# Expert lists kept in DRAM, y scattered by token and choice, and one bias product per expert

**Trace summary.** How to read it: one execution, slowest core, us unless ns; L and a number is a source line. 1 busy time by engine, 2 the same in 40 slices (tenths; PEclk the granted TensorE clock), 3 DMA queues, 4 the chain that set the end, 5 groups by cost and what they waited for, 6 DMA issues and landing times. The chain is left out here.

```text
span 2659.7 us, 55822 instructions
## 1 busy us (share of the span) xinstructions
PE 2483.8 (93%) x24306; PEld 1570.6 (59%) x24306; DVE 1042.5 (39%) x1703; ACT 640.1 (24%) x1147; POOL 196.5 (7%) x174
## 2 busy tenths in 40 slices
PE   7989987999999999999999899789798799899998
PEld 6658855344444444444444478467677677788887
DVE  5575344322222222222222344557555434422233
ACT  4353331000000000000000232456454223422222
POOL 0002000100000000001100200001221000000000
PEclk9989998999999999999999899999999899899999
DMA  5344312999999999999999732521101223122220
GB/s 204 111 178 139 111 42 102 414 416 417 416 417 416 417 416 416 416 416 416 416 416 416 299 114 80 190 72 43 45 4 47 111 91 127 56 102 95 95 95 32
DMA packets 125173, 586.96 MB, mean 221 GB/s; under 512 B 15824, under 2 KB 29776, under 8 KB 80400
## 3 DMA queue, kind: packets, MB, share of 16 engines
q1 hardware_dynamic: 99952, 539.07, 51.1%
q10 hardware_dynamic: 18176, 24.98, 2.7%
q0 software_dynamic: 6912, 20.98, 2.1%
HBM read 564.00 MB, written 20.97 MB: 220 GB/s over the span
## 5 line engine op out<-in xcount | busy, mean ns | idle before, releaser
L1254 PE MATMUL psum<-weight_ring,expert_xT 128*32 128x512 f32 x3120 | 343.0, 596 | 6.8 <-DVE expert_xT L1337 6.8
L368 DVE TENSOR_TENSOR w_low<-weight_ring,w_high 128x2048 fp32r<-128x2048 f32 (+1 forms) x92 | 213.4, 2321 | 322.9 <-ACT w_high L363 322.5
L1254 PE MATMUL psum<-more_weights,expert_xT 128*32 128x512 f32 x3024 | 336.6, 593 | 2.4 <-DVE expert_xT L1337 2.4
L1301 ACT ACTIVATE sigmoid<-gate 128x768 f32<-128x768 f32 x32 | 27.0, 843 | 991.3 <-DVE gate L1343 991.3
L1254 PEld LDWEIGHTS psum<-weight_ring,expert_xT 128*32 128x32 f32 x3120 | 102.0, 111 | 240.4 <-issue 238.9
L363 ACT CAST w_high<-weight_ring 128x2048 fp32r<-128x2048 f32 (+1 forms) x88 | 166.6, 1893 | 289.4 <-PE psum L402 144.4
L1254 PEld LDWEIGHTS psum<-more_weights,expert_xT 128*32 128x32 f32 x3024 | 95.4, 110 | 198.0 <-issue 191.9
L1343 DVE TENSOR_SCALAR gate<-psum 128x768 f32<-128x768 f32 x32 | 30.7, 958 | 451.8 <-PE psum L1260 451.8
L1274 PE MATMUL psum<-more_weights,expert_hT 128*32 128x256 f32 x3168 | 176.8, 379 | 1.5 <-DVE expert_hT L1361 1.5
L1216 POOL DMA_INDIRECT expert_x<-hidden,index x96 | 98.3, 1024 | 1060.0 <-DVE index L1326 855.6
L1274 PE MATMUL psum<-weight_ring,expert_hT 128*32 128x256 f32 x2976 | 166.3, 379 | 0.0
(11 more groups left out here) (537 smaller groups left out, 3910.9 us busy)
## 6 DMA issues: line engine op xcount, KB each, us to landing
weight_ring<-in_w_gu SPq DMA_DIRECT2D x130, 1024.0 KB, 17.4
more_weights<-in_w_gu SPq DMA_DIRECT2D x126, 1024.0 KB, 17.7
more_weights<-in_w_down SPq DMA_DIRECT2D x66, 1024.0 KB, 18.9
weight_ring<-in_w_down SPq DMA_DIRECT2D x62, 1024.0 KB, 18.2
weight_ring<-in_w_in SPq DMA_DIRECT2D x35, 1024.0 KB, 5.8
weight_ring<-in_w_ada SPq DMA_DIRECT2D x24, 1024.0 KB, 4.9
weight_ring<-in_w_ffn_in SPq DMA_DIRECT2D x22, 1024.0 KB, 4.8
expert_table<-expert_y ACTq DMA_DIRECT2D x128, 96.0 KB, 7.0
```

The lines of the kernel that those rows point to most:

```text
L368: self.m.nc.vector.tensor_tensor(low, w, high.bitcast(F32), ALU.subtract).then_inc(self.ready.sem, 1)
L1254: ins = T.matmul(ps[j][part(q), :], xT[:, j, k, :], w[:, :, q, :], start=(k == 0), stop=False)
L1301: nc.scalar.activation(s[:, :, :], g[:, :, :], ACT.Sigmoid, scale=1.702).then_inc(sig_done.sem, 1)
```

**Old kernel.**

| | us |
|---|---|
| median of 3 runs | 2670.55 (2666.36 to 2670.84) |
| the profiled execution | 2661.5 |
| its span, first to last instruction | 2659.7 |
| expert stage, first to last matmul of the experts | 456.8 to 1491.2 |
| exit, its first matmul to the first of the next stage | 1497.6 to 1546.5 |

**Task.**

```python
def moe_ffn(h, w_router, b_router, w_gu, b_gu, w_down, b_down):    # 32 experts, TOP_K = 4
    logits = xt @ w_router + b_router
    top_val, top_idx = lax.top_k(logits, TOP_K)
    gates = jax.nn.softmax(top_val, axis=-1)
    ...
    def expert_block(args):
        tok, g, e = args
        xb = xt[tok]
        hb = clamped_swiglu(xb @ w_gu[e] + b_gu[e])    # gate <= 7, up in -7..7
        yb = hb @ w_down[e] + b_down[e]
        return yb * g[:, None]
    ...
    y = y.at[row_tok].add(y_rows)
```

**Modification.**

- `project_and_route`: Pool fills a new array in DRAM, `expert_lists` (32 x 96 places of two numbers), with places that lie past the tables, as 3072 pieces of 8 bytes.
- `Slots.make` gets a signal and, ahead of its other work, makes for each token and choice a pair (the token's row in `hidden`, the row of the new table) and its place in the list; also zeros and the rows to be cleared.
- `experts`, Pool: gathers of experts 0 and 1 as before; then 16 indirect DMAs scatter the pairs into `expert_lists`; gather of expert 2; 16 indirect DMAs clear the table rows of choices that have no place; then, from the list, gathers of experts 3 to 31, and behind each the scatter of y of the expert three before. Places past the bounds are skipped in both.
- `experts`, ACT: the y stores go. Behind the first sigmoid ACT waits for the 16 scatters and reads the list back to SBUF with four DMAs, one for each group of 32 partitions.
- `experts`, DVE: lists by matmul are made for experts 0 and 1 (and the index of 2) only; between `swiglu(1)` and `copy_y(0)` DVE waits for the four DMAs and turns the list into indices. `leave_banks` adds the bias to the banks and clamps afterwards in SBUF.
- `experts`, PE: four bias matmuls into bank 7 behind the fourth unit, copied by ACT to `bias_rows`; no list matmuls from expert 2 on.
- `moe_exit`: `expert_table` has 512 x 4 rows, by token and choice. SP reads it with eight DMAs of 1 MB, ahead of its other loads; Pool's 16 gathers go.

The core of the diff:

```diff
 # experts, gpsimd
             gather()
-            for e in range(1, E):
-                pool.wait_ge(index_ready.sem, index_ready.at(e))
-                gather()
+            pool.wait_ge(index_ready.sem, index_ready.at(1))
+            gather()
+            pool.wait_ge(lists_made.sem, lists_made.at(1))
+            for t in range(NT):
+                for k in range(TOPK):
+                    nc.gpsimd.indirect_dma_start(listing, bass.IndirectOffsetOnAxis(ap=late.rows[:, t, k:k + 1], axis=0), late.pairs[:, t, k, :], None,
+                                                 bounds_check=E * CAP - 1, oob_is_err=False).then_inc(scattered.sem, 16)
+            pool.wait_ge(index_ready.sem, index_ready.at(2))
+            gather()
...
+            def y_out(e):
+                pool.wait_ge(y_copied.sem, y_copied.at(e + 1))
+                for j in range(NR):
+                    nc.gpsimd.indirect_dma_start(table_rows, bass.IndirectOffsetOnAxis(ap=rows_to[:, NR * e + j:NR * e + j + 1], axis=0), y[:, j, :], None,
+                                                 bounds_check=S * TOPK * NQ - 1, oob_is_err=False).then_inc(y_stored.sem, 16)
+
+            pool.wait_ge(lists_ready.sem, lists_ready.at(1))
+            for e in range(3, E):
+                pool.wait_ge(x_ready.sem, x_ready.at(NR * e))
...
+                y_out(e - 3)
 # experts, tensor, gate_up
-                    if k == GUN - 1:
+                    if k == 4:
                         pe.wait_ge(sel_ready.sem, e + sel_ready.at(1))
+                        for q in range(NQ):
+                            ins = T.matmul(ps[7][part(q), :], sel[:, :], by_quarters(bias[:, :])[:, :, q, :], start=True, stop=True)
+                        ins.then_inc(bias_done.sem, 1)
...
-                    if k == GUN - 1:
-                        for j in range(NR):
-                            for q in range(NQ):
-                                ins = T.matmul(ps[j][part(q), :], sel[:, :], by_quarters(bias[:, :])[:, :, q, :], start=False, stop=True)
-                        ins.then_inc(gu_done.sem, 1)
+                ins.then_inc(gu_done.sem, 1)
...
             with pe.Fori(2, LAST) as e:
-                gate_up(GUN, e, e, lambda: make_list(e))
+                gate_up(GUN, e, e)
 # experts, scalar
             def sigmoid(e):
+                act.wait_ge(bias_done.sem, e + bias_done.at(1))
+                nc.scalar.copy(shares[:, :], ps[7][:, :]).then_inc(bias_copied.sem, 1)
...
             sigmoid(0)
+            act.wait_ge(scattered.sem, scattered.at(16 * NT * TOPK))
+            for q in range(NQ):
+                act.dma_start(held[part(q), :, :], listing.rearrange("(n i) w -> i n w", i=ROUND)).then_inc(lists_held.sem, 16)
             with act.Fori(1, E) as e:
                 sigmoid(e)
-                y_out(e - 1, bass.ds(e - 1, 1))
 # experts, vector
+                V.tensor_tensor(g[:, :, :], gate_up_banks[:, :, 0:QD], share(0), ALU.add).then_inc(gate_step.sem, 1)
+                V.tensor_tensor(u[:, :, :], gate_up_banks[:, :, QD:2 * QD], share(1), ALU.add).then_inc(gu_freed.sem, 1)
+                dve.wait_ge(gate_step.sem, e + gate_step.at(1))
+                V.tensor_scalar(g[:, :, :], g[:, :, :], 7.0, None, ALU.min).then_inc(gate_ready.sem, 1)
...
+            swiglu(1)
+            dve.wait_ge(lists_held.sem, lists_held.at(16 * NQ))
+            V.tensor_scalar(rows_at[:, :], held[:, :, 0], quarter[:, :], None, ALU.add)
+            V.tensor_scalar(rows_to[:, :], held[:, :, 1], quarter[:, :], None, ALU.add).then_inc(lists_ready.sem, 1)
+            copy_y(0)
+            turn_h(1)
 # moe_exit, sync
+            for i in range(8):
+                sp.dma_start(pairs[i][:, :, :], rows[i // 2, i % 2]).then_inc(landed[i].sem, 16)
             m.ring.load(sp, 0)
             for h in range(2):
                 sp.dma_start(bd[32 * h:32 * h + 32, :], m.dram["b_down"][:, 512 * h:512 * h + 512]).then_inc(loaded.sem, 16)
 # moe_exit, gpsimd
-            for i in range(N):
-                nc.gpsimd.indirect_dma_start(fetched[i][:, :], None, rows,
-                                             bass.IndirectOffsetOnAxis(ap=slots[:, 0, i // TOPK, i % TOPK:i % TOPK + 1], axis=0)
-                                             ).then_inc(landed[i].sem, 16)
 # project_and_route, a new Pool part
+            Q.memset(pads[:, :, 1], float(2 * S * TOPK * NQ))
+            pool.wait_ge(loaded.sem, loaded.at(LOADS))
+            Q.tensor_scalar(pads[:, :, 0], tokf[0:ROUND, 0:1].to_broadcast([ROUND, E * NR]), float(NQ), float(NQ * S), ALU.mult, ALU.add
+                            ).then_inc(pad_made.sem, 1)
+            pool.wait_ge(pad_made.sem, pad_made.at(1))
+            pool.dma_start(listing.rearrange("(n i) w -> i n w", i=ROUND), pads[:, :, :]).then_inc(lists_filled.sem, 16)
+            pool.wait_ge(lists_filled.sem, lists_filled.at(16))
```

More of the change, by code:

```diff
@@ L1146, in list_rows, with experts @@
     return last
-def experts(m, st, lists, members, late, bias, eye, table, hidden):
+def experts(m, st, lists, members, late, bias, eye, table, hidden, listing):
     nc, ps, ring = m.nc, m.ps, m.ring
@@ L1219, in _ @@
             gather()
-            for e in range(1, E):
-                pool.wait_ge(index_ready.sem, index_ready.at(e))
-                gather()
+            pool.wait_ge(index_ready.sem, index_ready.at(1))
[7 more added lines that the diff above has]
+            gather()
+            for t in range(NT):
+                for k in range(TOPK):
+                    nc.gpsimd.indirect_dma_start(table, bass.IndirectOffsetOnAxis(ap=late.left[:, t, k:k + 1], axis=0), late.zeros[:, :], None,
+                                                 bounds_check=S * TOPK - 1, oob_is_err=False).then_inc(left_cleared.sem, 16)
+            def y_out(e):
[6 more added lines that the diff above has]
+                pool.wait_ge(x_ready.sem, x_ready.at(NR * e))
+                for j in range(NR):
+                    nc.gpsimd.indirect_dma_start(x[:, j, :], None, hidden, bass.IndirectOffsetOnAxis(ap=rows_at[:, NR * e + j:NR * e + j + 1], axis=0),
+                                                 bounds_check=NQ * S - 1, oob_is_err=False).then_inc(gathered[j].sem, 16)
+                y_out(e - 3)
+            for e in range(E - 3, E):
+                y_out(e)
+            pool.wait_ge(left_cleared.sem, left_cleared.at(16 * NT * TOPK))
+            pool.wait_ge(y_stored.sem, y_stored.at(16 * NR * E))
         @block.tensor
@@ L1368, in _ @@
             marks(slice(2, 3))
-            late(dve)
+            late.make(dve, lists_made)
             leave_banks(0)
@@ L1406, in moe_exit @@
     at = lambda kb, name, shape, dt=F32: place.at(kb, f"exit_{name}", shape, dt)
-    fetched = [at(32 + 4 * i if i < 15 else 128 + 4 * (i - 15), "fetched", [D]) for i in range(17)]
+    pairs = [at(32 + 8 * i if i < 7 else 128, "rows_pair", [2, D]) for i in range(8)]
+    fetched = [z[:, i, :] for z in pairs for i in range(2)] + [at(88, "whole", [D])[:, :]]
     turner = [at(116 + 0.5 * t, "scaled_ident", [P]) for t in range(NT)]
@@ L1432, in moe_exit @@
         "turned_copied", "shifted", "over_tables")
-    landed = [Signal(m, f"fetched{i}") for i in range(N)]
+    landed = [Signal(m, f"pair_landed{i}") for i in range(8)]
     over_landed = [Signal(m, f"fetched_over{i}") for i in range(4)]
-    rows, rows_over = (z.rearrange("e s d -> (e s) d") for z in (table, table_over))
+    rows, rows_over = table.rearrange("(t p b k) d -> t b p k d", p=P, b=2, k=2), table_over.rearrange("e s d -> (e s) d")
     nw = GUN + DNN
@@ L1596, in square @@
             def square(src, t, i):
[L1597 removed]
+                nc.scalar.activation(sinks[t][i], src, ACT.Square, scale=1.0 / 32, accum_out=stat[:, t, i:i + 1]).then_inc(squares.sem, 1)
             def shift_half(t):
@@ new lines, in make @@
+        V.tensor_scalar(past[:, 1, :, :], sf[:, :, :], float(CAP), float(2 * E * CAP), ALU.is_ge, ALU.mult).then_inc(self.step.sem, 1)
+        n[0] += 3
+        dve.wait_ge(self.step.sem, self.step.at(n[0]))
+        step_(V.tensor_scalar(pairs[:, :, :, 1], pairs[:, :, :, 0], float(TOPK), float(-NQ), ALU.mult, ALU.add))
+        step_(V.scalar_tensor_tensor(pairs[:, :, :, 1], self.iota[:, 0:TOPK].unsqueeze(1).to_broadcast([P, NT, TOPK]), float(NQ), pairs[:, :, :, 1], ALU.mult, ALU.add))
+        V.tensor_scalar(self.shares[:, 0, :, 0:NT].rearrange("p k t -> p t k"), pairs[:, :, :, 1], 1.0 / NQ, float(S * TOPK), ALU.mult, ALU.add).then_inc(self.step.sem, 1)
@@ L3370, in make @@
+        n[0] += 1
+        dve.wait_ge(self.step.sem, self.step.at(n[0]))
+        step_(V.scalar_tensor_tensor(self.left[:, :, :], past[:, 1, :, :], -float(S * TOPK) / (2 * E * CAP), self.shares[:, 0, :, 0:NT].rearrange("p k t -> p t k"), ALU.mult, ALU.add))
+        step_(V.scalar_tensor_tensor(past[:, 0, :, :], idf[:, :, 0:TOPK], float(CAP), sf[:, :, :], ALU.mult, ALU.add))
```

(4 more changed lines are left out.)

94 lines of the change are left out of this document (54 added, 40 removed).

**Estimate beforehand.** PE was taken to bound the expert loop, a hair ahead of the full DMA engines. Terms -28 + 0.8 + 32 + 3 + 20 = +28 us on 2670.5 gave 2698 us, own range 2690 to 2708, whole range 2666 to 2728.

**Effect.** Slower: a run takes 1.4% more time than it did.

| | before | after |
|---|---|---|
| median of four executions, us | 2668.45 (2664.82 to 2670.84) | 2703.12 (2700.51 to 2703.89) |
| the profiled execution, us | 2661.5 | 2703.9 |
| its span, us | 2659.7 | 2702.1 |

The ratio is 1.0135, with a 95% interval of 1.0114 to 1.0156: slower by 1.35%, 34.7 us by the medians. I had forecast 2698 us.

What follows compares the result with a forecast made beforehand.

Steps and rivals of the forecast that it cites:

- The loop's PE side: Expert loop on PE: dropped list matmuls save 15.7 us, fewer bias matmuls 12.4, together 28 us; 31.2 us an expert.
- The stall: PE stands before down of expert 1, from 536.8 to 569 us, while DVE waits for the list: +32 us (27 to 39).
- ACT's second sigmoid: In the loop, behind ACT's wait for pair scatters and four DMA issues: adds at most 2 us to the list wait.
- One packet for one: List reload: each 8-byte piece passes one weight packet on a DMA engine, 768 pieces an engine taking 768 turns.
- Low clock: PE after the list stall runs at a granted clock of 0.50 for some 4 us: +3 us with the ends.
- B: Rival: the list blocks SP's issues too, weights run out near 520 us; about 2680 us, chance 0.07.
- D: Rival: 8-byte pieces of the list are slow by themselves, 63 ns each; 2723 us, chance 0.11.
- E: Rival: neither the list stall nor the exit stall appears; 2645 us, chance 0.04.
- rival A: List reload: small pieces share a turn, six to a turn, so no stall; 2672 us, chance 0.14.
- The exit: b_down lands behind eight table loads on SP's queue, 23.8 us instead of 4.7; with a 1 us later block, +20 us.
- rival C: In the exit, b_down does not wait for the table loads; 2679 us, chance 0.07.
- The block's begin: The exit block begins 1 us later, from three scatters of 1.24 us one after the other before landing.

Runs made afterwards that it cites:

- wide_reload: Changed kernel with the list read back as 384 pieces of 256 bytes and turned in SBUF by DVE: 2686.39 us, ratio 1.0070.
- wide_bias_each: wide_reload with the bias product made twelve times for each expert again, so only the list matmuls are gone: 2686.81 us, ratio 1.0076.
- bias_once: Kernel before the change, with only the bias product made once per expert (4 matmuls instead of 12): 2664.68 us, ratio 0.9979.
- one_reload: Changed kernel with one list reload from DRAM instead of four, three DVE copies filling the other quarters: 2699.14 us, ratio 1.0113.
- reload_by_pool: Changed kernel with the four list reloads issued by Pool after its table clears instead of by ACT: 2701.45 us, ratio 1.0130.
- b_down_first: Changed kernel with SP issuing the two b_down loads ahead of the exit's eight table loads: 2684.82 us, ratio 1.0056.
- best: Changed kernel with wide list reload, b_down and table loads issued before the experts' block ends, Pool's last waits given to SP: 2660.03 us, ratio 0.9956.

**Why the prediction was right, and where it was not.**

**The loop's PE side held.** Forecast 31.2 us for an expert, measured 31.18; four bias matmuls take 587.01 - 586.79 = 0.22 us. From down of expert 1 to the last y it is 27 us less than before, where 28 were forecast. But it held only with the stall in front of it. I had written that the buffers, full after the stall, give 27 us, of which the loop needs 9; the other half of that sentence, 10 us in hand without a stall, is what wide_reload ran into. "-28" was never to be had by itself: from the first to the last copy of y wide_reload gains 16.7, the lists alone 14.0 (wide_bias_each), the bias alone 7.6 (bias_once, some 3 us of what is missing there being the late store).

**The stall: right in kind, wrong in its first victim.** The step that failed is "ACT's second sigmoid ... adds at most the 2 us of its own chain". I had seen that ACT's issues stand ahead of expert 1's sigmoid, and priced an issue at nothing. ACT's first list issue was taken in 0.34 us, but the second was held for 31 us, until the weights had run out. As four issues of 96 pieces are taken in 1.80 us together (wide_reload) and one of 3,072 in 0.34 (one_reload), I infer that the queue takes only so many pieces. ACT's copy for expert 1 stood behind that, so PE stopped at 517.25 (before gate/up of expert 2), and not at 536.8. The steps behind that held as numbers. One packet for one: 750 and 752. Weights run out 17.6 us after PE stops (554.4 for 536.8): some 16 (533 for 517). Pieces alone 13 to 28 ns: 15. Low clock 3 us: 2.9. The stall was 25.2 + 2.9 = 28.1 us for a forecast of 35: PE stopped 20 us sooner, but the pieces, most of them still to come, were sooner alone as well. one_reload shows the mechanism as I had described it, in the place that I had given; reload_by_pool shows the place, with 64 pieces in a turn. Of the other rivals, B falls because SP stood for lack of buffers and not behind the list, D because a piece takes 15 ns and not 63, E because both stalls are there.

**The rule of several pieces in a turn**, rival A: the Trainium skill (DMA: Bandwidth & Descriptors, Queues, rings and completion order) gives typically 9 to 17 descriptors for a packet, and at most 64. The traces show the upper figure on Pool's queue (64 pieces in a packet, reload_by_pool) and neither on ACT's, where a packet was one piece. What A would have made of the time no run shows, as Pool's list was issued later and stood behind the clears.

**The exit: right, a little small.** b_down behind the table: 26.5 - 4.7 = 21.8 us for a forecast of 19. b_down_first takes it back, so rival C falls. What the further 2.7 us are I did not test.

**The block's begin was mis-sized.** The term "+1" from three scatters measured 7.7: first issue of the exit less last copy of y is 1506.97 - 1493.0 = 14.0 us after and 1497.58 - 1491.3 = 6.3 before. I counted the stores' landing, which ended at 1500.4, and not what Pool does behind it: a DRAIN of 6.1 us (6105 or 6106 ns in eight kernels here), before the block ends. The wait for the stores ends 7.5 us behind the last copy of y, 1.6 more than before; the rest of the 7.7 is the drain. Before, ACT stored y, and Pool, done with its gathers, had drained by 1434 us.

**The sum.** Forecast -28 + 0.8 + 32 + 3 + 20 = +28. Measured up to the end of the exit: +2.0 at the start (+0.8), -27.1 for the loop, 26.9 for the stall with its clock less what expert 1 saves (some 34), 7.7 for the block's end (1), 21.8 for the exit (19): +31.2, the terms being rounded. The medians moved by 34.7 for the 28 forecast. On the median of the four runs of before that is 2668.45 + 31.2 = 2699.7 us, some 3.5 short of the 2703.1 measured, well within what the stretch behind the exit varies by; I had added to 2670.5, the median of three of them. The stall was forecast 7 too high, the block's end 7 too low, and the base 2 too high; 2698 owes some of its closeness to that.

**What to carry to other kernels.**

A list read back in 8-byte pieces on ACT's queue costs a turn of the DMA engines for each, beside a stream of weights, and holds the engine that issues it as well; on Pool's queue the pieces share turns, and the weights lose that time. Read it in wide rows and turn it on chip, and look up what stands behind an issue on its engine, not only who waits for its data. A saving on one of two nearly equal limits is worth the distance to the other one and no more, which an experiment without the new stall shows and the changed kernel hides. And whatever a stage needs first is loaded first: 128 KB of bias behind 8 MB cost 22 us.

**What the runs showed of the hardware that was not expected.**

- A DMA issue is not free when its queue is full: of four with 3,072 pieces each, ACT spent 0.34 us in the first and 31 us in the second, 37.55 in all, while a queue beside it was busy. When the second, third and fourth were taken (532.3, 536.8 and 538.4 us), ACT's queue had moved 2,242, 6,021 and 8,124 packets of the 6,144, 9,216 and 12,288 pieces issued, so I estimate that some 3,200 to 4,200 stood in it. Four with 96 pieces each took 1.80 us in all (wide_reload).
- Places that a scatter skips need not be free. The 16 clears write hardly anything, yet their queue moved 751 packets of 0.00 MB from 506 to 520 us, one for each packet of weights. What these packets are the trace doesn't say.
- The same list of 8-byte pieces went one piece to a packet on ACT's queue and 64 to a packet on Pool's. There, from 537 to 550 us, 234 packets of Pool's queue and 240 of the weights' took 13 us x 16 / 237 = 0.88 us for a pair on an engine; a weight packet of 8 KB takes 0.32 us at 416 GB/s, so I estimate 0.56 us for 64 pieces, 9 ns each.
- Pool's DRAIN at the end of a block with indirect DMAs: 6.1 us behind landed stores, 8.9 to 9.4 us when it begins with stores under way (best, its repeat and the two with four loads ahead), 12.6 us behind the gathers in the kernel before.
